# Scaling the one-hot gate rows on ScalarE, with the gate pairs spaced by a smaller VectorE share

## The diff under test

ScalarE scales the four one-hot rows of a group with four activations of 128 columns each, in place, for both groups of a pair ahead of the two PSUM copies. VectorE's multiplication is gone. TensorE waits for four scaled rows per group. The VectorE share of a pair in the budget is 2.5 in place of 4.3; the cost of a pair stays 5.0.

```diff
     def scalar_gates(self, act, pair):
         groups = (2 * pair, 2 * pair + 1)
         for b in groups:
+            d, t = divmod(4 * b, P)
+            act.wait_ge(self.one_ready, b + 1)
+            for n in range(4):
+                own = self.one[b % 4][:, 0, n, :]
+                act.activation(own, own, ACT.Copy, scale=self.dT[:, d, 2, t + n:t + n + 1]).then_inc(self.one_scaled, 1)
+        for b in groups:
             u, at = divmod(b, 8)
             act.wait_ge(self.g_psum, b + 1)
...
                               self.iota[:, :, :].unsqueeze(2).to_broadcast([P, 2, 4, PK]), ALU.is_equal).then_inc(self.one_ready, 1)
-            dve.wait_ge(self.one_ready, b + 1)
-            dve.tensor_tensor(own[:, 0], own[:, 0], self.dT[:, d, 2, t:t + 4].unsqueeze(2).to_broadcast([P, 4, PK]),
-                              ALU.mult).then_inc(self.one_scaled, 1)
             yield
...
-            pe.wait_ge(self.one_scaled, b + 1)
+            pe.wait_ge(self.one_scaled, 4 * b + 4)
...
-    beats += [("turned", 0, 3, 0, 0)] + [("gates", b, 5.0, 4.3, 2) for b in range(Dense.GROUPS // 2)]
+    beats += [("turned", 0, 3, 0, 0)] + [("gates", b, 5.0, 2.5, 2) for b in range(Dense.GROUPS // 2)]
```

## The computation

```python
def peer(x, w_pq, sub_keys, expert_u, expert_v):
    ...
        s = jnp.einsum('thpd,hpkd->thpk', q, sub_keys).astype(jnp.float32)
        sv, si = lax.top_k(s, P_TOPK)
        cand = (sv[:, :, 0, :, None] + sv[:, :, 1, None, :]).reshape(P_BLOCK, P_HEADS, P_TOPK * P_TOPK)
        cidx = (si[:, :, 0, :, None] * P_KEYS + si[:, :, 1, None, :]).reshape(P_BLOCK, P_HEADS, P_TOPK * P_TOPK)
        fv, fi = lax.top_k(cand, P_TOPK)
        eidx = jnp.take_along_axis(cidx, fi, axis=-1)
        g = jax.nn.softmax(fv, axis=-1)
        act = jax.nn.gelu(jnp.einsum('thkd,td->thk', expert_u[eidx], xi).astype(jnp.float32), approximate=False)
        return jnp.einsum('thk,thkd->td', (g * act).astype(xi.dtype), expert_v[eidx])
```

## The kernel as it stood

| | before |
|---|---|
| time, median of 3 | 4449.3 us (4437.98 to 4453.1) |
| span of the profiled execution | 4437.8 us |
| TensorE matmul, VectorE, ScalarE, GpSimd busy, share of the span | 78%, 70%, 18%, 41% |
| gate stage, 2575 to 2805 us: VectorE busy | 220.2 of 230 us |
| gate stage: ScalarE busy | 103.2 of 230 us |
| gate stage: DMA share, GB/s, first and second half | 0.57, 165 and 0.61, 182 |
| 3200 to 3600 us: TensorE, VectorE busy; DMA share, GB/s | 359.6, 349.2 us; 1.02, 404 |
| first and last start of the expert steps' VectorE product (L2547) | 2827.8, 4326.9 us |
| last accumulation of a gathered row (L3103) | 4391.8 us |

### Its profile

The page is one execution under the profiler, slowest core; times in us unless marked ns, Lnnn a source line. Parts: engine busy times, 40 slices in busy tenths (PEclk is TensorE's granted clock), DMA queues, the critical chain, the costliest instruction groups (busy, mean ns, idle before and its releaser), DMA issues.

```text
span 4437.8 us, 36936 instructions
## 1 busy us (share of the span) xinstructions
PE 3449.6 (78%) x11236; PEld 1993.9 (45%) x11236; DVE 3111.1 (70%) x6072; ACT 779.3 (18%) x1337; POOL 1821.3 (41%) x1566
## 2 busy tenths in 40 slices
PE   7765859865797569774789766798998899889980
PEld 2434455443544445453455456454444444444440
DVE  1133041126877888887679889788888888888896
ACT  1141021012203321232121244210000000000000
POOL 0000000006655556632123422466666666666664
PEclk9877979977899779886899877899999999999995
DMA  6111113259988789975667756899999999999996
GB/s 271 46 49 39 48 38 102 83 185 337 371 300 299 266 322 388 360 261 185 200 234 264 251 174 190 307 409 409 408 403 398 409 409 393 409 395 410 409 401 247
DMA packets 458285, 1228.90 MB, mean 277 GB/s; under 512 B 41236, under 2 KB 186276, under 8 KB 456044
## 3 DMA queue, kind: packets, MB, share of 16 engines
q0 software_dynamic: 221184, 805.40, 48.2%
q1 hardware_dynamic: 129904, 211.40, 13.8%
q10 hardware_dynamic: 107024, 210.04, 12.7%
HBM read 1159.90 MB, written 66.79 MB: 276 GB/s over the span
## 4 chain that ended last, share of the span: by engine, by line
DVE 28%; DMA 19%; PE 13%; issue 10%; POOL 4%; ACT 2%; SPq 1%; ACTq 0%; DVEq 0%; POOLq 0%
DMA expert_rows<-in_expert_u,expert_index 10%; DVE expert_rows L3085 10%; PE ps_all L2263 5%; POOL expert_rows L2861 4%; DMA expert_rows<-in_expert_v,expert_index 3%; DVE acc L3103 3%; DVE keep L2535 2%; PE ps_all L2286 1%; DMA hT<-in_w_blk 1%; PE ps_all L1725 1%; PE ps_all L1688 1%; DMA qk_b<-side 1%; DVE side L2547 1%; PE ps_all L1691 1%; DVE hot L2973 1%
## 5 line engine op out<-in xcount | busy, mean ns | idle before, releaser
L2861 POOL DMA_INDIRECT expert_rows<-in_expert_v,expert_index x768 | 920.1, 1198 | 783.2 <-DVE dots L3085 463.2
L2861 POOL DMA_INDIRECT expert_rows<-in_expert_u,expert_index x768 | 891.7, 1161 | 826.9 <-DVE acc L3103 407.0
L3103 DVE SCALAR_TENSOR_TENSOR acc<-expert_rows,weights,acc 128x1024 f32<-128x1024 f32 x756 | 942.9, 1287 | 124.4 <-DMA expert_rows<-in_expert_v,expert_index 121.4
L3085 DVE CUSTOM_DVE_ANT_0 expert_rows<-expert_rows,h_rows_sb 128x1024 f32<-128x1024 f32 x768 | 916.9, 1222 | 74.0 <-DMA expert_rows<-in_expert_u,expert_index 65.6
L2582 PE MATMUL ps_all<-branchT,side 128*128 128x512 f32 x1536 | 737.4, 633 | 131.8 <-DVE side L2547 128.9
L2573 PE MATMUL ps_all<-hT,branchT 128*128 128x384 f32 x2048 | 683.8, 487 | 13.6 <-DMA branchT<-in_expert_uT 13.6
L2582 PEld LDWEIGHTS ps_all<-branchT,side 128*128 128x128 f32 x1536 | 306.3, 203 | 523.5 <-issue 344.1
L2573 PEld LDWEIGHTS ps_all<-hT,branchT 128*128 128x128 f32 x2048 | 390.3, 191 | 313.0 <-issue 76.1
L2263 PE MATMUL ps_all<-hT,side 128*128 128x384 f32 x1152 | 396.3, 502 | 41.5 <-ACT hT L2344 18.5
L2263 PEld LDWEIGHTS ps_all<-hT,side 128*128 128x128 f32 x1152 | 224.3, 196 | 201.6 <-ACT hT L2344 19.1
L2562 PE MATMUL ps_all<-keep 128*128 128x128 f32 x768 | 151.4, 368 | 79.6 <-DVE keep L2535 55.1
(11 more groups left out here) (416 smaller groups left out, 4228.3 us busy)
## 6 DMA issues: line engine op xcount, KB each, us to landing
branchT<-in_expert_uT ACTq DMA_DIRECT2D x128, 512.0 KB, 7.1
branchT<-in_expert_vj ACTq DMA_DIRECT2D x128, 512.0 KB, 9.3
w_mod_ring<-in_w_mod SPq DMA_DIRECT2D x12, 2048.0 KB, 10.0
gate_rows<-branchT ACTq DMA_DIRECT2D x12, 2048.0 KB, 10.4
keep<-gate_rows ACTq DMA_DIRECT2D x32, 768.0 KB, 12.2
side<-in_w_blk SPq DMA_DIRECT2D x40, 512.0 KB, 6.3
expert_rows<-in_expert_u,expert_index POOLq DMA_INDIRECT x768, 15.2
expert_rows<-in_expert_v,expert_index POOLq DMA_INDIRECT x768, 10.3
```

The lines of the kernel that those rows point to most:

```text
L2861: pool.indirect_dma_start(rows[:, r % ROWS, :], None, io[table], bass.IndirectOffsetOnAxis(ap=eidx[:, q % 3, k:k + 1], axis=0)).then_inc(r ...
L3085: dve.tensor_tensor_reduce(rows[:, r % ROWS, :], rows[:, r % ROWS, :], h2[:, :], 1.0, 0.0, ALU.mult, ALU.add, dot[:, j, k:k + 1]).then_inc ...
L3103: dve.scalar_tensor_tensor(own, rows[:, r % ROWS, :], wgt[:, j, k:k + 1], own, ALU.mult, ALU.add).then_inc(row_used, 1)
```

## Expected

VectorE was taken to bound the gate stage, and saturated DMA the experts and gathers behind it. The span was about 4330 + 20 + 40 = 4390 us, 48 below 4437.8, so the time about 4401 us, range 4378 to 4434.

## On the chip

The edit hardly moved the run time (+0.2%).

| | before | after |
|---|---|---|
| time, median of 22 runs each | 4446.89 us (4436.94 to 4453.74) | 4454.43 us (4443.78 to 4464.84) |
| ratio of after to before, 95% interval | | 1.002 (1.0012 to 1.0027) |
| span of the profiled execution | 4437.8 us | 4459.2 us |
| VectorE, ScalarE busy over the span | 70%, 18% | 68%, 20% |

The change made the kernel 0.2% slower, a difference that the interval keeps apart from zero. I had forecast 4401 us.

What follows compares the result with a forecast made beforehand.

Steps and rivals of the forecast that it cites:

- VectorE bounds the gate stage, and sheds 66.4 us: Gate stage: VectorE, busy 220 of 230 us, loses 66.4 us of scaling, then needs 225 to 230 us with more gathered rows.
- A pair costs ScalarE about 5.1 us: Gate stage: 8 x 0.30 + 2 x 1.065 us plus some wait, about 5.1 us a pair, 245 us for 48.
- some wait for TensorE: Gate stage: the unitemised remainder of ScalarE's 5.1 us a pair, beside eight scalings and two copies; 0.57 us in the sum.
- the stage grow by 20 us: Gate stage: ScalarE becomes a near bound at 245 us for 48 pairs, so the stage grows by about 20 us.
- The way to the other side: Gate stage: ScalarE waits for TensorE in each pair, over 6.2 us; stage grows 70 us, time about 4465; chance of slower 0.07.
- Some 3.4 halves of gathered rows move into the stage: Gate stage: 48 pairs spread over 4.7 halves, not 1.3, so about 3.4 halves, 54 rows, move where DMA has room.
- The expert stage keeps its pace: Expert steps: pace unchanged, so the stage ends near 4350 instead of 4330 us.
- The three halves that trail the experts disappear: After the last expert step: 48 gathered rows, 65 us, are gone; about one expert step remains, then 35 to 40 us of dense sums.

## Looking back

### Why the prediction was wrong

**The main cause.** The change took 4454.4 us and not the forecast 4401, because ScalarE, which got the scaling, ran each pair of groups as one chain: scale two groups, wait for TensorE, copy, wait again, copy. In a typical pair of the trace that is 5.97 us. The stretch from the first one-hot write to the first expert product grew by 69.5 us (251.9 to 321.4), which gave back all that the wider spacing gained behind it: 19.0 us in the expert steps and 45.8 us behind them. It was shown by reordering alone: with the scaling of the next pair put ahead of the copies of this one, the same work took 260.7 us in that stretch and the kernel 4396.0 us, ratio 0.987 to before. It isn't the spacing: with ScalarE's scaling and the old spacing the stretch still took 310.1 us, and the kernel 4507.2.

**VectorE bounds the gate stage, and sheds 66.4 us: right about its work.** Before, it was busy for 220 of 230 us. I had forecast 225 to 230 us of work after the change; it was 231 of 295 us there, so it was no longer the bound. With ScalarE's wait taken out by the new order it was the bound again, busy for 227.5 of 231 us.

**A pair costs ScalarE about 5.1 us: this is the step that failed.** The durations were nearly right. I had interpolated 0.30 us for a 128-column activation; eight took 2.40 us in a row. The copies were 1.06 to 1.09 us each, as before. What was mis-sized is "some wait for TensorE": 0.57 us in my sum, 1.02 + 0.62 = 1.64 us in the trace. I had given the wait a size instead of following the order of the program. TensorE can't start a group before its four rows are scaled, and ScalarE can't start the next pair before TensorE has finished both groups of this one. So a pair is four scalings (1.33 us to TensorE's start), two TensorE groups (3.75 us) and one copy (1.06 us), together 6.1 us less 0.2 us in which neighbouring activations overlap, and not the sum of ScalarE's own work. With the scaling a pair ahead and nothing to wait for, a pair took 4.06 us. I had the stage grow by 20 us, and it grew by 69.5.

**TensorE's clock is part of the 1.64 us.** In the typical pair the granted clock was 0.50 throughout, and two groups took 3.75 us. Where it was 1.00, in the run scaled a pair ahead, two groups took 2.30 us. Before the change a group took 1.58 us on average (151.4 us for 96), after it 1.77 us (170.2 us). The period follows TensorE's time nearly one to one: pairs of the changed kernel with 2.94, 3.22 and 3.75 us of TensorE, and no DMA to issue, took 5.16, 5.43 and 5.97 us. From this I estimate 5.4 us a pair, 258 us for 48, at the speed of before, and 4.5 us, 217 us for 48, at the full clock, which is less than VectorE's work. So at the speed of before the chain would have missed the forecast 5.1 us by some 0.3 us a pair, and the lower clock made that 0.9 us. These are estimates; no run held the order and changed the clock.

**The way to the other side, as I had put it, is nearly what happened.** It named ScalarE waiting for TensorE in each pair in program order, over 6.2 us a pair, 70 us of growth, and 4465 us. The typical pair took 5.97 us, the growth was 69.5 us, and the time 4454.4. The mechanism can be read off the code, and I had treated it as unlikely.

**Some 3.4 halves of gathered rows move into the stage: right.** 84 rows were handled in the gate stage after, 31 before, 53 more; I had said 54.

**The expert stage keeps its pace: roughly.** It took 1480.1 us and not 1499.1, and with the old spacing restored 1500.0. Counted from the program, the 128 expert steps lie in halves 42 to 94 after and 38 to 91 before, 53 halves instead of 54; that this is the 19 us is argued, not shown by a run.

**The three halves that trail the experts disappear: partly.** I expected about one expert step behind the last rows and 35 to 40 us after that. Instead the last expert steps lie in half 94, the dot-product half of the last unit, which has no rows of its own left, and the last unit's 16 accumulations (19.3 us) still ran behind them; the end took 65.1 us, not 111.

**The 4401 us would have been partly luck.** Where ScalarE's wait was taken away, the time was 4396.0 us, close to the forecast, but by three misses that cancel: the end was 25 us longer than the forecast 40, the expert products 17 us shorter than before, and the growth of the stage 9 us and not 20.

**The cost of one activation.** For an activation of 128 columns with a per-partition scale, the Trainium skill ("ScalarE: Activation LUTs", section "What ACT_TABLE_LOAD costs") gives 186 ns + 0.833 ns a column + 93 ns for the scale operand, with 93 ns of overlap between neighbours, so as an estimate 386 ns for one and a start every 293 ns in a row. The trace agrees: 387 ns mean, and eight in 2.40 us, a start every 288 ns.

**What would have told me.** The trace of before showed the dependence: 83 of ScalarE's 96 copies already waited for TensorE, 124.3 us in all. It also had TensorE's time, 1.58 us a group. With the scaling put on the engine that also waits for the product, the question was not how busy ScalarE gets, but how long the loop ScalarE, TensorE, ScalarE is.

### What to carry to other kernels

When work moves to an engine that later consumes what the work feeds, add up the loop through the other engine in program order, and not the engine's busy time: here 4.06 us of work made a period of 5.97 us. Take the other engine's time at its slow clock too, if the loop leaves it idle. Such a loop could here be opened by order alone, by issuing the producer's part of the next step ahead of the consumer's part of this one; it needs buffers for both steps, which were there. A stage can have two bounds of nearly the same length. With the wide spacing and the scaling left on VectorE, VectorE's work made the stretch up to the first expert product 325.4 us long (the kernel took 4458.4 us); with the scaling moved, ScalarE's chain made it 321.4. Then taking one bound away shows next to nothing until the other goes too.

### What the runs showed of the hardware

Neighbouring activations overlap: the records of ScalarE's 128-column scalings are 387 ns long, but eight in a row end after 2.40 us, a start every 0.29 us. Count times mean, 384 x 0.387 = 149 us, overstates what the scaling takes of the engine; its busy time of 116.1 us, in which overlaps count once, agrees with 48 x 2.40 = 115 us. Two PSUM copies behind the scalings took 1.94 us back to back when scaled a pair ahead, and 2 x 1.06 = 2.12 us where a wait separated them.

The granted TensorE clock fell when the groups were spread out. Over a stretch it is a mix of the two levels, 1.2 and 2.4 GHz: 0.76 and 0.72 in the two parts of the gate stage before, 0.54 and 0.56 with the wide spacing alone (VectorE's gaps between groups), 0.63 and 0.57 with ScalarE's scaling and the old spacing (ScalarE's gaps), and after the whole change (behind the busy times of the engines):

```profile
2592.00:2737.00 145.00, 83.20 (x379) 76.42 (x380) 116.46 (x144) 108.43 (x249) 63.42 (x41) 0.62 0.72 219
2737.00:2887.00 150.00, 87.02 (x390) 79.91 (x389) 114.66 (x155) 110.14 (x247) 58.98 (x43) 0.58 0.75 233
```

With the next pair's scaling put ahead it was 0.70 and 0.75. Two pairs of TensorE's groups of that run, with the same work:

```profile
2705.21 3.75 PE L2566 MATMUL ps_all<-keep 128*128 128x128 f32 x16 [1.27 <-issue]
2709.94 2.30 PE L2566 MATMUL ps_all<-keep 128*128 128x128 f32 x16 [0.98 <-issue]
```

The granted clock was 0.50 over the first and 1.00 over the second. In the typical pair of the changed kernel two groups took 3.75 us at 0.50, after 2.23 us of idle time. So a slower TensorE lengthens the very chain that leaves it idle, and over whole stages more idle time came with a lower clock: TensorE waited 79.6 of 227 us before (0.76 and 0.72), and 129.4 of 295 us after (0.62 and 0.58). That the wait brought the clock down is inferred from this and not shown by a run. The Trainium skill ("TensorE: Matmul & The Clock Gate", section "HAM oscillation — how this bites in real kernels") describes short bursts of matmuls that start at the lower clock after each wait for a DMA. Here the waits were for ScalarE, and the typical pair agrees; but in the run scaled ahead 1.76 us of idle time came ahead of a pair at 2.30 us (from 2645.94) and 0.86 us ahead of one at 3.75 us (from 2656.85), so the idle time just ahead of a pair does not tell its clock.
